# New priority tables for the instruction order of a hybrid decoder layer on eight cores

**Profile.** How to read it: one execution, slowest core, us unless ns; L and a number is a source line. 1 busy time by engine, 2 the same in 40 slices (tenths; PEclk the granted TensorE clock), 3 DMA queues, 4 the chain that set the end, 5 groups by cost and what they waited for, 6 DMA issues and landing times.

```text
span 1535.5 us, 27118 instructions; the slowest of 8 cores (1530.7 to 1535.5 us)
## 1 busy us (share of the span) xinstructions
PE 1520.1 (99%) x8846; PEld 856.5 (56%) x8846; DVE 798.4 (52%) x1563; ACT 764.4 (50%) x1294; POOL 231.4 (15%) x441
## 2 busy tenths in 40 slices
PE   8999999999999999999999999999999999999998
PEld 5555555555555555555555555555555555555556
DVE  6422027886786665922236642056656895753124
ACT  4321146788854675612335431156767698552134
POOL 2011011101101111011101212121212121211120
PEclk9999999999999999999999999999999999999999
DMA  9699939876886686998976886565776455665463
GB/s 205 153 185 224 234 120 212 180 176 151 181 219 164 180 190 193 208 190 199 197 187 189 244 274 167 182 200 161 205 229 204 150 192 176 214 190 187 152 219 118
DMA packets 79898, 291.74 MB, mean 190 GB/s; under 512 B 8912, under 2 KB 9040, under 8 KB 79760
## 3 DMA queue, kind: packets, MB, share of 16 engines
q0 software_dynamic: 62480, 224.39, 59.5%
q1 hardware_dynamic: 17280, 65.61, 11.1%
HBM read 291.05 MB, written 61.30 MB: 229 GB/s over the span
## 4 chain that ended last, share of the span: by engine, by line
PE 95%; DMA 4%; issue 0%; POOL 0%; ACT 0%; DVEq 0%; DVE 0%; POOLq 0%; ACTq 0%; SPq 0%
PE P L726 95%; DMA wring<-wall 2%; DMA xs<-xin 1%; DMA wsc<-wring 1%; DMA wring<-wsc 0%; POOL wring L789 0%; ACT fp L740 0%; POOL xs L812 0%; DVEq L1286 0%; ACT qp L740 0%; DVE hy L744 0%; ACT big L740 0%; ACT hy L740 0%; POOLq L1280 0%; DVE big L744 0%
## 5 line engine op out<-in xcount | busy, mean ns | idle before, releaser
L726 PE MATMUL P<-hy,wring 128*128 128x416 bf16 (+2 forms) x6080 | 1089.7, 338 | 2.4 <-DMA wring<-wall 1.6
L726 PEld LDWEIGHTS P<-hy,wring 128*128 128x128 bf16 x6080 | 593.7, 98 | 474.1 <-issue 7.6
L740 ACT ACTIVATE fp<-P 128x416 f32<-128x416 f32 (+2 forms) x521 | 263.4, 514 | 600.9 <-PE P L726 579.1
L726 PE MATMUL P<-big,wring 128*128 128x416 bf16 (+3 forms) x2510 | 439.5, 331 | 1.0 <-DMA wring<-wsc 1.0
L744 DVE TENSOR_TENSOR big<-P,fp 128x416 bf16<-128x416 f32 (+1 forms) x255 | 148.6, 587 | 379.2 <-PE P L726 360.0
L726 PEld LDWEIGHTS P<-big,wring 128*128 128x128 bf16 x2510 | 241.5, 98 | 180.5 <-issue 1.8
L789 POOL DMA_DIRECT2D wring<-wsc x300 | 158.4, 528 | 802.0 <-PE P L726 770.4
L744 DVE TENSOR_TENSOR fp<-fp 128x416 f32<-128x416 f32 (+2 forms) x205 | 116.2, 570 | 176.6 <-ACT fp L740 170.2
L740 ACT ACT_TABLE_LOAD x119 | 152.7, 1283 | 35.6 <-PE P L726 31.7
L789 POOL DMA_DIRECT2D wring<-wall x127 | 67.4, 535 | 461.6 <-PE P L726 404.2
L758 DVE SCALAR_TENSOR_TENSOR fp<-P,par_sb,fp 128x416 f32<-128x416 f32 (+1 forms) x120 | 76.5, 644 | 5.8
(11 more groups left out here) (50 smaller groups left out, 435.9 us busy)
## 6 DMA issues: line engine op xcount, KB each, us to landing
wring<-wsc POOLq DMA_DIRECT2D x300, 512.0 KB, 4.9
wring<-wall POOLq DMA_DIRECT2D x109, 512.0 KB, 10.2
wsc<-wring SPq DMA_DIRECT2D x100, 512.0 KB, 8.6
yout<-big SPq DMA_DIRECT2D x6, 832.0 KB, 6.1
wring<-wall POOLq DMA_DIRECT2D x18, 256.0 KB, 5.6
xs<-xin SPq DMA_DIRECT2D x4, 832.0 KB, 7.9
xs<-xin POOLq DMA_DIRECT2D x7, 416.0 KB, 13.6
xs<-xin POOLq DMA_DIRECT2D x2, 832.0 KB, 35.4
```

Of the source, the lines that this page charges most:

```text
L726: ins = e.matmul(o, ev(lhs_list[k]), ev(rhs_list[k]), start=(start and k == 0), stop=(stop and k == nk - 1))
L740: return S.op("act", lambda e: e.activation(out=ev(out), in_=ev(in_), func=func, **kw), reads, writes, dur, tbl=TBL.get(func), prio=prio)
```

**Timings so far.**

- time, median: 1538.53 us
- profiled execution: its own time / its span: 1537.04 us / 1535.5 us
- spans of the eight cores: 1530.7 to 1535.5 us
- granted TensorE clock (mean of core 2, the slowest): 0.999
- busy VectorE / ScalarE / GpSimd: 798.4 / 764.4 / 231.4 us
- chain that ended last: TensorE / DMA: 95% / 4%
- moved by DMA: 291.74 MB, mean 190 GB/s

**Task.**

```python
x = x + 0.5 * rmsnorm(swiglu(rmsnorm(x, g1), w_gate1, w_up1, w_down1), g1_post)   # 1024 -> 2816 -> 1024
u = rmsnorm(x, g_mix) @ w_in                                                      # 1024 -> 7168
a_b, a_c, a_x, b_x, b_gate, g_a, g_b = split(u)
y_a = (a_b * dwconv3(a_c * a_x)) @ w_out_a
y_b = (gelu(b_gate) * rglru(dwconv4(b_x))) @ w_out_b          # h = a_t * h + u_t along the tokens
x = x + rmsnorm((sigmoid(g_a) * y_a + sigmoid(g_b) * y_b) @ w_o, g_mix_post)
x = x + 0.5 * rmsnorm(swiglu(rmsnorm(x, g2), w_gate2, w_up2, w_down2), g2_post)
```

**Patch.** All numbers of five tables are replaced: LAGS (109 values), STARTS, LOADS and ENDS (4 groups x 109 values each) and the seven offsets of CLASSES. No operation, dependency, buffer or shape differs, and the scheduler's model is the same. The new values were made outside the kernel, with a doubled delay between dependent instructions of one engine and from six model executions of an order with scattered transfer times. The tables are cut to their first lines here.

```diff
 LAGS = [
-     165.1, -32.66, -42.72, -334.5, 128.28, 739.43, -59.92, -39.12, -7.44, -481.51, -22.87, -485.17, -132.25, -28.82, 255.75, 171.25,
+     -76.2, 200.29, 58.33, -535.53, 69.48, 1084.09, -74.19, 11.57, -252.05, -467.52, -107.92, -698.96, -305.57, -216.3, 337.85, 38.66,
...
 STARTS = [
     [
-     -772.42, -426.85, 1157.71, 247.54, 2383.75, 537.87, -218.67, 1771.84, -110.07, -686.49, 399.61, 1490.29, 498.41, 593.67, -1001.8, 5.52,
+     -792.87, 719.9, 22.31, 809.48, 1201.27, -252.07, -782.78, 1652.63, 104.54, 55.88, -188.24, 594.45, -152.44, 718.98, -254.3, -1264.07,
...
 LOADS = [
     [
-     34.96, 8.1, 58.37, 198.79, -28.9, 98.15, -291.42, -422.78, -234.95, 37.22, -138.93, 34.35, -592.35, -308.02, -6.6, -35.0,
+     98.67, 34.62, 60.22, 208.31, 65.97, -71.65, -349.86, -602.96, -346.7, -150.59, -127.91, -35.28, -802.59, -764.72, -76.14, -117.9,
...
 ENDS = [
     [
-     384.84, -438.34, 678.57, 413.0, 843.92, 486.71, -50.07, 415.16, -11.75, 322.61, 78.13, 119.5, -280.01, 491.18, -304.34, -180.76,
+     34.77, 388.1, 143.87, -102.23, 497.86, 712.67, 36.21, 519.56, -275.34, -217.91, -124.24, 859.44, 422.88, 287.62, 93.21, 666.39,
...
-CLASSES = {"first": (0, -254.74),
-           "load": (0, 96.85),
-           "out": (0, -39.18),
-           "post": (1, -47.52),
-           "pre": (1, -99.13),
-           "weights": (2, -19.73),
-           "work": (0, 54.75)}
+CLASSES = {"first": (0, -276.23),
+           "load": (0, 83.08),
+           "out": (0, -44.87),
+           "post": (1, -54.44),
+           "pre": (1, -148.92),
+           "weights": (2, -28.23),
+           "work": (0, 84.37)}
```

**Estimate beforehand.** TensorE was taken to bound the kernel almost everywhere, busy 99% of the span. At most 3.0 + 2.9 = about 6 us could be won, mostly cancelled by misplaced fetches: net about 1 us, so 1537 us, range 1530 to 1549 us.

**Outcome.** The edit hardly moved the run time (-0.18%).

The kernel after took 1535.23 us (median of 22 executions) against 1537.86 us before (22): a ratio of 0.9982, 95% interval 0.9976 to 0.9989, or 2.8 us less (0.0018 x 1537.5), clear of the noise and far below 2%. In some executions of both kernels the cores of one half of the chip are granted a lower clock and the time is longer by some per cent; the medians count these, the ratios and all other comparisons leave them out. The profiled execution took 1534.02 us; its cores span 1530.7 to 1532.4 us, where the kernel before had 1530.7 to 1535.5 us. In these two executions the mean over the eight cores fell from 1533.3 to 1531.7 us: the slowest cores gained more than the others, and the time is that of the slowest.

The account below looks back on a forecast made before the run.

Parts of the forecast that it names:

- TensorE bounds the kernel, and only its idle time can be won: Whole span: TensorE is busy 99% of it and the change only reorders the same work, so little can be won.
- Some 6 us could be won at most, 3.0 in the middle and 2.9 in the first 60 us; a few misplaced fetches cancel most of it; net 1 us: TensorE idle time: at most about 6 us (0.4%) won; misplaced weight fetches, up to 1.0 us each, leave about 1 us.
- Half of the idle time in the first 60 us: First 60 us: the new order could at best remove half of TensorE's 5.8 us idle there, 2.9 us.
- 3.0 us idle in the middle: Between 60 and 1500 us: TensorE idles only 3.0 us, all of which the new order could at best remove.
- Three late fp32 fetches, 1570 us: Shared first pass: weights asked too late, TensorE waits for three 10.2 us fetches, about 1570 us; over 2% slower: chance 0.05.

**Why the prediction was nearly right.**

The main cause of the 2.8 us lies in the order behind 564 us. With the old order up to there and the new one behind it, the kernel took 0.9988 of the old time (interval 0.9979 to 0.9997), of the whole change's 0.9982; with the new order only up to 373 us it took 0.9999 (0.9989 to 1.0009).

What could be traced there is that the old order brought two units of bf16 weights too late for TensorE, near 967 and 1147 us, and that the new order brings them in time. All waits for such weights were 1.33 us in the mean over the cores and 2.9 us on the worst, and are 0.11 us with the new order. With the old order kept and the late fetches, with some beside them, moved one place forward, the waits at both places were gone in the profiled execution, and over all executions the mean span of the cores fell by 0.9 us, of the whole change's 1.2 us. With the two fetches two places later, the waits grew by 6.0 us in the mean, the mean span by 9.0 us and the time by 0.67% (interval 0.50 to 0.84%).

These late weights carry most of the gain in the mean of the cores, but only a part of the gain in the time, which is that of the slowest core: over all executions, moving them took 0.8 us off the slowest core, of the whole change's 2.4 us. What else in the order behind 564 us brings the slowest core down is not shown.

What was said, step by step:

- "TensorE bounds the kernel, and only its idle time can be won": right. Busy time stayed at 1520 us, and idle time fell from 15.4 to 12.6 us on the slowest core.
- "Some 6 us could be won at most, 3.0 in the middle and 2.9 in the first 60 us; a few misplaced fetches cancel most of it; net 1 us": the direction was right and the size too small, 2.8 us against about 1. Both terms were too large and in part cancel, so that coming near is partly luck; the range of 1530 to 1549 us would have held no gain at all, too. Of the gain of 6 us, 1.3 us of idle time came in the mean over the cores. Of the loss next to nothing came, since the new order brought no new waits to speak of: for fetches from fp32 TensorE waits 0.44 us in the mean before and 0.46 us after, and idle time from 60 to 940 us is 0.4 and 0.5 us.
- "Half of the idle time in the first 60 us": this part did not come. The mean over the cores fell by 0.2 us. With the new order up to 373 us and the old one behind it, the kernel took 0.9999 of the old time (interval 0.9989 to 1.0009); with the old order up to 564 us and the new one behind it, 0.9988 (0.9979 to 0.9997).
- "3.0 us idle in the middle", read on the slowest core, showed one wait of 1.0 us for the scratch, which holds the bf16 weights. The other cores, not looked at, waited up to 2.9 us, nearly all of it for the same two fetches. For the time only the slowest core counts: taking its own waits for the scratch off every core's span leaves 1534.5 us as the slowest, 1.0 us less than 1535.5. The time fell by more because the new order brought the cores closer together, from 5.2 to 2.6 us between the slowest and the fastest over all executions; moving the late fetches alone left 4.7 us.
- "Three late fp32 fetches, 1570 us": did not happen; with the new order TensorE waits on no core more than 1.5 us in all for such fetches.

Open: how much of the 2.8 us hangs on the late fetches alone. Moving them gave a time of 0.9993 (0.9983 to 1.0002), an interval that holds both no gain and nearly all of it; the spans of the slowest cores point to about a third. The waits were read in one execution of each kernel, so that it is not known whether the moved fetches still came late in others. That stores on the other queue made the second fetch slow (9.7 us, DMA share 0.91 meanwhile) was read from the trace and not tried.

**What to carry to other kernels.**

Where one engine is busy 99% of the span, read its waits on every core before pricing a new order: a single late fetch showed 0 us on one core and 1.6 us on another, and the slowest core sets the time. The cheapest test of such a wait is to move that one fetch in its queue, forward and back, and to leave all else as it is. A gain that shows only between two different cores of two executions (here 1.7 us in the first 60 us) is to be checked against the mean of all cores. And a gain read from one profiled execution is to be checked against the spans of all executions: with the late fetches moved, the profile showed 1.5 us less in the mean of the cores, all executions 0.9 us, and the slowest core 0.8 us.

**What was not expected of the hardware.**

A long wait of TensorE cost more than its length. Behind waits of up to 1.6 us the granted clock stayed at 1.00 (2.4 GHz). Behind a wait of 5.7 us it was 0.50 (1.2 GHz) over 4 us and 0.75, a mixture of both levels, over the next 4 us, and 20 matmuls took 6.38 instead of 3.68 us. At the shorter waits of that run both were seen: 1.00 behind one of 2.75 us, but 0.68 over 5 us around the end of one of 2.5 us on another core, and a fall to 0.75 over 4 us behind one of 3.7 us. In these traces the length of the wait alone does not tell whether the clock falls. The Trainium skill, page "TensorE: Matmul & The Clock Gate", Part 1 (the clock gate), says that the engine's clock is gated down to half when it has been idle and released by activity; by that rule a wait after which the clock has fallen is paid twice, and the trace agrees with the two levels above.

The same kind of fetch, 512 KB from the scratch, landed after 6.5 us at one place and 9.7 us at another, with DMA shares of 0.61 (960 to 967 us) and 0.91 (1137 to 1147 us). The Trainium skill, page "DMA: Bandwidth & Descriptors", Latency and other measured facts, says that a lighter load of the memory makes a transfer's fixed cost smaller; the two landings go that way, but a DMA share is not the load of the memory, and no run here separates that from the sharing of bandwidth.
